# Order of split, product and table load at the start of a stage

### Which function is being tuned?

```python
def sq_relu_mlp(h, w1, w2):
    return jnp.square(jax.nn.relu(h @ w1)) @ w2

def swiglu(x, w_gate, w_up, w_down):
    return (jax.nn.silu(x @ w_gate) * (x @ w_up)) @ w_down

def second_block(x, mem, norm_g, ...):
    for l in range(DEPTH):
        h = swiglu(rms_norm_2(x, ng[0]), ...)          # f0, f2
        x = x + 0.5 * rms_norm_2(h, ng[1])
        h = rms_norm_2(x, ng[2])                       # then m0, m1
        ...
        h = memory_xattn(rms_norm_2(x, ng[4]), ...)    # x0, x1
        ...
        h = swiglu(rms_norm_2(x, ng[6]), ...)          # f1, f3
        x = x + 0.5 * rms_norm_2(h, ng[7])
    return x
```

### What was edited?

In the single-kind stage (mlp1) the first tile's product and its split go ahead of the lower half of panel 3. The tiny activation that loads a function table leaves `pre_norm`: in the SwiGLU stages it stands behind the cast of panel 3 in `hidden_act`, in m0 behind the casts of panels 3 to 10, in m1 behind the last root of the stage.

```diff
 def hidden_act(...):
                 for n in range(HALVES, after_up(0, kinds) + HALVES):
                     upper(tag, n)
+                act.activation(small[:, 1:2], eps6, func)
                 n = looped(tiles, per)
                 step_(0)
...
-            def pre_norm(tag, gain, wait, func, held=None):
+            def pre_norm(tag, gain, wait, held=None):
...
                 root(tag)
-                act.activation(small[:, 1:2], eps6, func)
...
-            pre_norm("m0", gain_of(2), added("f0"), ACT.Silu, held=("f0", half_gain(0)))
+            pre_norm("m0", gain_of(2), added("f0"), held=("f0", half_gain(0)))
             uppers("m0", 3, 11)
+            act.activation(small[:, 1:2], eps6, ACT.Silu)
             evacuate("m0_roots", "pe", ROOTS, ps[:, 3, 0:4])
...
-            pre_norm("m1", gain_of(10), added("f2"), ACT.Exp, held=("f2", half_gain(2)))
+            pre_norm("m1", gain_of(10), added("f2"), held=("f2", half_gain(2)))
             uppers("m1", 3, 7)
...
             s.step(act.activation(RS[:, 1, LAT], ps[:, 3, 0:T], ACT.Sqrt, bias=eps6, scale=1.0 / 128).then_inc(act_done, 1), "ds_kvrms")
+            act.activation(small[:, 1:2], eps6, ACT.Exp)
             memory_out("x1", 0, 4)
...
 def hidden_dve(...):
-                    if held and kinds == 1:
+                    first = t == 0 and i is None
+                    if held and kinds == 1 and not first:
                         lower(tag, held[0], i)
...
-                    for n in held[2 - kinds:]:
+                    for n in held if first else held[2 - kinds:]:
                         lower(tag, n, i)
```

More of the change, by code:

```diff
@@ L1698, in ffn @@
             def ffn(tag, which, half, wait, nxt=None, held=None):
-                pre_norm(tag, gain_of(which), wait, ACT.Silu, held)
+                pre_norm(tag, gain_of(which), wait, held)
                 hidden_act(tag, FF2_TILES, 2, ACT.Silu, nxt)
```

### Where does the old version spend its time?

How to read it: one execution, slowest core, us unless ns; L and a number is a source line. 1 busy time by engine, 2 the same in 40 slices (tenths; PEclk the granted TensorE clock), 3 DMA queues, 4 the chain that set the end, 5 groups by cost and what they waited for, 6 DMA issues and landing times.

```text
span 2437.8 us, 39037 instructions
## 1 busy us (share of the span) xinstructions
PE 2288.0 (94%) x15726; PEld 1963.1 (81%) x15726; DVE 1479.0 (61%) x2342; ACT 914.5 (38%) x1437; POOL 45.3 (2%) x45
## 2 busy tenths in 40 slices
PE   6999799999999989999999979999999999898997
PEld 2653478888757679999998867789989989677997
DVE  4579564444436746676666874476676674636665
ACT  3222532222222624443444442443453452325433
POOL 0000000000003000000002000000000000000000
PEclk8999899999999999999999998999999999899999
DMA  7667222222212045545554311345545544133553
GB/s 274 242 233 288 92 78 95 95 91 100 87 61 96 8 138 181 182 164 190 181 181 139 121 37 45 104 165 181 181 143 185 182 140 144 44 130 109 184 181 113
DMA packets 93987, 340.44 MB, mean 140 GB/s; under 512 B 10272, under 2 KB 12448, under 8 KB 93600
## 3 DMA queue, kind: packets, MB, share of 16 engines
q1 hardware_dynamic: 92528, 333.42, 40.4%
q10 hardware_dynamic: 1328, 5.21, 0.6%
HBM read 337.54 MB, written 1.05 MB: 139 GB/s over the span
## 4 chain that ended last, share of the span: by engine, by line
PE 87%; DVE 6%; ACT 4%; DMA 1%; issue 1%; POOL 0%; SPq 0%; POOLq 0%; DVEq 0%; ACTq 0%
PE ps L514 20%; PE ps L516 20%; PE ps L515 20%; PE ps L492 2%; PE ps L685 2%; PE ps L872 2%; PE ps L619 2%; DMA ring<-weights 1%; PE ps L526 1%; PE ps L764 1%; PE ps L885 1%; PE ps L527 1%; PE ps L1131 1%; PE ps L948 1%; PE ps L537 1%
## 5 line engine op out<-in xcount | busy, mean ns | idle before, releaser
L1901 DVE TENSOR_TENSOR WS<-ring,WS 128x1024 fp32r<-128x1024 f32 x463 | 568.5, 1230 | 397.5 <-ACT WS L1390 396.3
L1390 ACT CAST WS<-ring 128x1024 fp32r<-128x1024 f32 x463 | 482.0, 1043 | 591.2 <-PE ps L516 529.8
L514 PE MATMUL ps<-HS,WS 128*128 128x256 f32 x1888 | 537.5, 285 | 6.9 <-DVE WS L1901 6.9
L515 PE MATMUL ps<-HS,WS 128*128 128x256 f32 x1888 | 534.9, 283 | 0.0
L516 PE MATMUL ps<-HS,WS 128*128 128x256 f32 x1888 | 534.8, 283 | 0.0
L514 PEld LDWEIGHTS ps<-HS,WS 128*128 128x128 f32 x1888 | 363.1, 192 | 9.2 <-DVE WS L1901 8.2
L515 PEld LDWEIGHTS ps<-HS,WS 128*128 128x128 f32 x1888 | 363.1, 192 | 1.0 <-issue 1.0
L516 PEld LDWEIGHTS ps<-HS,WS 128*128 128x128 f32 x1888 | 363.0, 192 | 0.0
L514 PE MATMUL ps<-HTS,WS 128*128 128x256 f32 x960 | 273.1, 284 | 4.5 <-DVE HTS L1980 3.7
L515 PE MATMUL ps<-HTS,WS 128*128 128x256 f32 x960 | 272.3, 284 | 0.0
L516 PE MATMUL ps<-HTS,WS 128*128 128x256 f32 x960 | 272.3, 284 | 0.0
(11 more groups left out here) (391 smaller groups left out, 3279.6 us busy)
## 6 DMA issues: line engine op xcount, KB each, us to landing
ring<-weights SPq DMA_DIRECT2D x633, 512.0 KB, 3.3
X<-xs ACTq DMA_DIRECT2D x1, 2048.0 KB, 8.6
con<-const ACTq DMA_DIRECT2D x1, 2016.0 KB, 10.1
X<-mem ACTq DMA_DIRECT2D x1, 1024.0 KB, 6.2
y<-X SPq DMA_DIRECT2D x4, 256.0 KB, 2.1
vecs<-vec SPq DMA_DIRECT2D x1, 311.5 KB, 7.3
con<-const SPq DMA_DIRECT2D x1, 130.0 KB, 8.5
```

Source lines behind the costliest of these rows:

```text
L514: pe.matmul(dst, w[0][:, cut], upper, start=first, stop=False, skip_group_check=True)
L515: pe.matmul(dst, w[0][:, cut], lower, start=False, stop=False, skip_group_check=True)
L1390: act.copy(WS[:, split % HALVES, 0, :], ring[:, panel % RING, :]).then_inc(uppers_ready, 1)
L1901: dve.tensor_tensor(WS[:, split % HALVES, 1, :], ring[:, panel % RING, :], WS[:, split % HALVES, 0, :].bitcast(F32), ALU.subtract).then_in ...
```

### What were the times without the change?

| what | value |
|---|---|
| time, median of 3 | 2436.06 us (2435.39 to 2438.23) |
| profiled execution's own time, span | 2439.91 us, 2437.8 us |
| PE busy, share of the span | 2288.0 us, 94% |
| DVE busy | 1479.0 us, 61% |
| ACT busy | 914.5 us, 38% |
| granted clock, mean | 0.969 |
| ACT casts of a panel (line 1390) | 463, mean 1043 ns |
| DVE lower halves (line 1901) | 463, mean 1230 ns |
| table loads at line 1688 | 6, 1283 ns each (7.7 us) |
| DVE idle before the lower half of panel 3, waiting for its cast, in f0, m0, f1, m1 | 0.77 us each |
| table loads in m1: line 1838 (Sqrt), line 1601 (Exp) | 1.28 us from 2049.78, 1.28 us from 2103.03 |
| ACT idle after the first; DVE's step before the first Exp ends | 7.11 us; at 2104.45 |
| mlp1, third panel: distance of matmul starts | 0.21 us for the first 16, then 0.12 us |

### Did it help?

The edit hardly moved the run time (-0.43%).

The changed kernel took 2425.89 us (median of 6 runs, 2422.64 to 2430.41) beside 2436.27 us of the kernel before (6 runs, 2431.27 to 2438.23): 10.4 us less, ratio 0.9957 with a 95% interval of 0.9944 to 0.9971.

The account below looks back on a forecast made before the run. TensorE, busy for 94% of the span, was taken to bound the kernel. Gains of 4.5 + 2.1 + 1 = 7.6 us (0.3%) gave a predicted 2428.5 us, range 2426.5 to 2431.5.

Parts of the forecast that it names:

- Table load ahead of the cast, six stages: In f0, m0, f1, f2, m1 and f3, the load moved behind panel 3's cast gains about 0.75 us each, 4.5 us.
- Product ahead of the lower half in mlp1: In mlp1 the product starts 2.1 us earlier; TensorE's wait shrinks from 3.71 to about 1.6 us.
- The clock behind that wait: In mlp1 the clock probably stays up for the 16 matmuls behind the wait: up to 1.5 us, counted as 1.
- Sqrt and Exp loads saved in m1: In m1 the saved Sqrt and Exp loads were not on the path: nothing gained.
- The next wait only met sooner: At the first down product or weights in the ring, the six 0.75 us are given back; about 2433.5 us.

### Why the direction was right and the range was not

The main cause of the gain is that TensorE waits 6.5 us less at seven places and that its clock no longer falls behind one of them, which is 1.5 us more. These 8.0 us are shown place by place in the traces. The other 2.4 us of the 10.4 first measured stand at no place that the change touches; that they are the clock's chance is argued below, and not shown.

- **Table load ahead of the cast, six stages** (the four SwiGLU stages f0 to f3 and the mixers m0 and m1). The prediction took the gain per stage to be the 0.77 us that VectorE idled for the cast of panel 3, the fourth weight panel, and not the 1.28 us of the load, because the reciprocal would then end last. Measured: 0.73 to 0.74 us in each of the six stages, 4.41 us in sum, and 4.42 us when the loads were moved alone, in both traces of that kernel. In f0 this only just fitted, as TensorE had waited 0.76 us there and not 1.24 as in the other five. That the reciprocal ends last was shown too: with it run over half of the tokens (0.95 instead of 1.75 us) the remaining wait of 0.51 us vanished. The Trainium skill, ScalarE: Activation LUTs, section "What ACT_TABLE_LOAD costs", gives about 1283 ns for the load and about 1380 ns for a drain; the trace agrees on the load (1.28 us) and shows no drain beside it: before the change the cast began 1.40 us after the load did, and 0.20 us of that is the tiny activation.
- **Product ahead of the lower half in mlp1**, the squared-ReLU MLP. Predicted: a gain of 2.1 us, the wait falling from 3.71 to about 1.6 us. Measured: 1.65 us, with the whole change and with the order changed alone.
- **The clock behind that wait.** Predicted: up to 1.5 us, counted as 1. Measured: 1.5 us; the granted clock of that stretch rose from 0.87 to 1.00. With 20 matmuls whose result nothing reads put into the old wait, the product started no sooner and the clock stayed up, so the idleness was the cause of the fall. This term was mis-sized by 0.5 us, which makes the local sum 8.0 us (4.41 + 2.07 + 1.5) instead of 7.6.
- **Sqrt and Exp loads saved in m1.** Predicted: nothing. The middle of m1 took 1.6 us longer with the whole change, and as much in a kernel with no load moved, so the traces show nothing gained there by the saved loads.
- **The next wait only met sooner.** This was the prediction's way to no gain, and it did not happen: the wait ahead of f1's first down product was 0.20 us before and after, and the lead stayed.
- **The range, 2426.5 to 2431.5 us.** This is the step that failed: 2425.89 us lies 0.6 us below it. The three local terms at their measured size would have given 2428.1 us (2436.06 - 8.0). The range took the time before as known from three runs that lay within 3 us, and the clock as changed in mlp1 only.

Neither held. In 33 later runs on one chip the kernel before alone took 2426.07 to 2438.22 us, with mean granted clocks of 0.977 to 0.968; over all runs 0.001 of clock goes with 1.5 us. The first measurement also had a slower kernel before than the second (2436.27 and 2434.85 us), while the changed kernel hardly moved (2425.89 and 2426.22 us).

Which stretches run at half clock differs between traces with the same code there: m0's output product ran at 0.92 in two traces and at 1.00 in a third, all three without moved loads, and two traces of one kernel, with the loads moved alone, took 188.3 and 184.6 us from m1's panel 3 to x1. In the profiled pair such differences made 5.5 us ahead of the first changed instruction (weights arriving and clock) and 3.4 us behind mlp1. Two sets of 12 runs of the kernel with the loads moved alone came out at 2434.5 and 2429.35 us, on two chips; their mean clocks (0.9689 and 0.9703) account for 2 of these 5 us. The Trainium skill, TensorE: Matmul & The Clock Gate, section "What's actually happening", says that the window over which activity is watched is free-running, so that the same kernel shows different numbers of slow matmuls from run to run; the two traces of that kernel agree, with mean granted clocks of 0.968 and 0.972.

Measured a second time beside 18 runs of the kernel before, the change brought 7.5 us by the ratio (4.6 to 10.5), at the same mean clock, which holds the 8.0 us of the traces. At equal clock over all runs it is 8.1 us, with a standard error of 0.5 us; that figure leaves out what the clock gives and stands beside the 6.5 us of waits, and the 1.6 us between them are not explained. With the order in mlp1 changed alone the time was 2433.27 against 2434.51 us, ratio 1.0, with an interval that ends at 2.7 us less; so the 3.6 us of that part are shown by its trace and not by its time.

One thing stays open: whether the moved loads also make the slow stretches behind mlp1 shorter. In all five traces with moved loads m0's output product ran without the slow stretch, and in one of the three without. From the middle of m0 to the end of that product it is worth 2.2 us. Behind mlp1, outside the six waits, the whole change and the moved loads alone gained 3.4 to 3.6 us in three of four traces and lost 0.35 us in the fourth; the order alone gained nothing there, and the 20 matmuls in mlp1's wait, with no load moved, 2.1 us. Whether starting 0.74 us earlier makes this likelier, or it was luck, these runs don't tell.

### What carries over to other kernels?

When something is taken from ahead of a wait, the gain is the time to whatever ends second: here the reciprocal capped a 1.28 us load at 0.74 us, and the idle time on the row of the waiting engine (0.77 us) said so. A wait of TensorE can cost more than its length, as the clock may fall in it (here a wait of 3.71 us cost 1.5 us more behind it); look at the spacing of the matmuls behind it. With gains of a few microseconds in 2,400, compare the same instruction in two traces and the mean granted clock beside the time, since the median of a dozen runs can hide 4 us.

### What did the runs show of the hardware that was not expected?

- The kernel before, with no change, spread over 12 us (0.5%) in 33 runs, and the mean granted clock went along with it: correlation -0.90 over 51 runs, 1.3 us per 0.001.
- Where the granted clock was 1.00 throughout, durations repeat very closely: 183.81 us from f1's first down product to f2's first panel in the kernel before, within 0.02 us of it in all seven other traces.
- VectorE's reciprocal of 128x256 float32 takes 1.75 us and one of 128x128 0.95 us, while the product of two 128x256 operands takes 0.42 us.
